# A two-block network on one core: which engine issues seven context weight loads inside the expert passes

### What does this kernel compute?

```python
def hierarchical_moe(x, w_group, w_expert, w13, w2):      # in each of the two layers of the first block
    ...                                                   # top group, top 2 experts of it, rows sorted by expert
    def expert_block(args):
        xb, e = args
        hcat = xb @ w13[e]                                # 1024 x 1024 per expert
        hid = jax.nn.silu(hcat[:, :EXPERT_FF]) * hcat[:, EXPERT_FF:]
        return hid @ w2[e]                                # 512 x 1024 per expert
    ...

def _layer(x, ctx, c, c_ctx, w_ada, ...):                 # second block; its first layer's context products
    ...                                                   # depend on ctx alone, not on the first block
    pc = hc @ (w_in if update_ctx else w_in[:, :KV_COLS])
    ...
```

### What was edited?

One condition more in the table that says which loads ScalarE issues: a context group is not in it any more. SyncE's loop issues every load that is not in the table, so the seven groups are now issued by SyncE, at their place in the order of use, after the same wait for the release of their slot (the down product). The expert blocks with slots freed by a down product, the token rows and the stores of results stay with ScalarE. No byte more or less is moved, and no product changes.

```diff
         earlier = {m: max(x for x in here if x < m and x % MOE_SLOTS == m % MOE_SLOTS) for m in here if m >= MOE_SLOTS}
-        behind_down = {m: last_use[x][1] for m, x in earlier.items() if last_use[x][0] == "down"}
+        behind_down = {m: last_use[x][1] for m, x in earlier.items() if last_use[x][0] == "down" and loads[m] not in CTX_GROUPS}
```

### Where does the old version spend its time?

How to read it: one execution, slowest core, us unless ns; L and a number is a source line. 1 busy time by engine, 2 the same in 40 slices (tenths; PEclk the granted TensorE clock), 3 DMA queues, 4 the chain that set the end, 5 groups by cost and what they waited for, 6 DMA issues and landing times. The chain is left out here.

```text
span 3635.7 us, 39836 instructions
## 1 busy us (share of the span) xinstructions
PE 3180.0 (87%) x16263; PEld 1626.0 (45%) x16263; DVE 992.3 (27%) x1987; ACT 769.3 (21%) x1581; POOL 249.9 (7%) x261
## 2 busy tenths in 40 slices
PE   8998997967688799878777777999989989999999
PEld 4447963333232344633232323455544435556444
DVE  2425633100000200733000003046620211176202
ACT  1412252100000100611000002434530012245200
POOL 0014410000000100010000001110000001100000
PEclk9999998988889899989888998999999999999999
DMA  6431434889979843238979996330112111121121
GB/s 202 171 122 58 203 114 161 371 350 424 400 315 392 307 151 143 43 105 348 426 328 382 397 427 248 92 85 15 50 58 72 67 46 41 45 46 47 47 80 48
DMA packets 186617, 675.39 MB, mean 186 GB/s; under 512 B 64420, under 2 KB 70818, under 8 KB 160192
## 3 DMA queue, kind: packets, MB, share of 16 engines
q1 hardware_dynamic: 153296, 494.35, 36.1%
q10 hardware_dynamic: 22688, 143.66, 9.7%
q0 software_dynamic: 10448, 34.77, 2.7%
HBM read 613.61 MB, written 63.05 MB: 186 GB/s over the span
## 5 line engine op out<-in xcount | busy, mean ns | idle before, releaser
L1728 PE MATMUL banks<-weight_ring,experts_xT 128*32 128x512 f32 (+1 forms) x2352 | 398.7, 617 | 54.6 <-DMA weight_ring<-in_moe_w 37.1
L2792 PE MATMUL banks<-weight_ring,cols 128*128 128x512 f32 x672 | 294.9, 601 | 15.5 <-PEq L2935 7.8
L1746 PE MATMUL banks<-weight_ring,experts_hT 128*32 128x512 f32 (+1 forms) x1184 | 215.7, 653 | 66.7 <-DMA weight_ring<-in_moe_w 65.7
L1728 PEld LDWEIGHTS banks<-weight_ring,experts_xT 128*32 128x32 f32 (+1 forms) x2352 | 115.4, 120 | 260.2 <-issue 241.8
L2792 PE MATMUL banks<-weight_ring 128*128 128x512 f32 x480 | 208.6, 596 | 5.8 <-PEq L2768 4.0
L2792 PEld LDWEIGHTS banks<-weight_ring,cols 128*128 128x128 f32 x672 | 129.0, 193 | 180.3 <-issue 180.3
L1728 PE MATMUL banks<-cols,experts_xT 128*32 128x512 f32 (+1 forms) x576 | 190.7, 611 | 0.9 <-DMA experts_slot<-in_moe_w 0.9
L3322 PE MATMUL banks<-cols,weight_ring 128*128 128x512 f32 x416 | 182.8, 592 | 2.1 <-PEq L291 2.1
L713 PE MATMUL banks<-cols,weight_ring 128*128 128x512 f32 x384 | 170.8, 601 | 1.1 <-PEq L291 1.1
L3037 ACT ACTIVATE pairs_p<-banks,pairs_low 128x768 f32<-128x768 f32 (+1 forms) x160 | 130.5, 815 | 177.5 <-DVE pairs_low L3093 88.1
L1765 DVE TENSOR_TENSOR experts_hid<-banks,experts_hid 128x512 f32<-128x512 f32 x32 | 22.1, 692 | 486.4 <-ACT experts_hid L1753 486.4
(11 more groups left out here) (473 smaller groups left out, 4523.7 us busy)
## 6 DMA issues: line engine op xcount, KB each, us to landing
weight_ring<-in_moe_w SPq DMA_DIRECT2D x97, 2048.0 KB, 16.2
weight_ring<-in_moe_w ACTq DMA_DIRECT2D x32, 2048.0 KB, 19.9
cols<-in_moe_w SPq DMA_DIRECT2D x30, 2048.0 KB, 19.5
weight_ring<-in_w_in SPq DMA_DIRECT2D x20, 2048.0 KB, 8.0
experts_slot<-in_moe_w SPq DMA_DIRECT2D x18, 2048.0 KB, 19.5
weight_ring<-in_w_ada SPq DMA_DIRECT2D x12, 2048.0 KB, 12.0
cols<-in_moe_w ACTq DMA_DIRECT2D x12, 2048.0 KB, 20.2
weight_ring<-in_a_w_in SPq DMA_DIRECT2D x8, 2048.0 KB, 11.9
```

The lines of the kernel that those rows point to most:

```text
L1728: mm = pe.matmul(bank[a:a + n, :], self.xT[:, 4 * part + k, a:a + n], slots(r, part)[:, k, c:c + 512], start=part == k == 0, stop=part == ...
L1746: mm = pe.matmul(self.out[c][a:a + n, :], self.hT[:, f, a:a + n], slots(r, 2)[:, f, c * 512:c * 512 + 512], start=f == 0, stop=f == 3)
L2792: mm = pe.matmul(ps[i % 8][0:u.shape[0], 0:u.shape[1]], u.lhs(w, k), u.rhs(w, k), start=k == 0, stop=k == u.kd - 1)
```

### How fast was the old version?

| what | value |
|---|---|
| time, median of 3 | 3640.68 us (3639.69 to 3647.47) |
| the profiled execution | 3637.51 us, span 3635.7 us |
| TensorE matmul busy | 3180.0 us, 87% of the span |
| ScalarE busy | 769.3 us, 21% |
| DMA issues of expert blocks by SyncE | 145 of 2048 KB, median 16.2 to 19.5 us to landing |
| DMA issues of expert blocks by ScalarE | 47 of 2048 KB, median 15.8 to 20.2 us |
| DMA issues of context groups by ScalarE | 6 of 2048 KB (medians 35.7, 56.9 and 29.4 us by the tile they land in), 1 of 1024 KB (6.8 us) |
| token rows by ScalarE | 28 of 512 KB, median 28.6 us |

### Did it help?

The edit saved 0.69% of the run time.

The changed kernel takes 3620.72 us (median of 4 runs, 3609.24 to 3624.91) against 3644.07 us of the kernel before in the same comparison. The ratio is 0.9931, with a 95% interval of 0.9901 to 0.996. The profiled execution spans 3614.8 us, against 3635.7 us. Repeated later beside an experiment, the same kernel had a ratio of 0.9923 (0.9897 to 0.9949).

A forecast was written before the change was run, and what follows sets the result against it. It took TensorE to be held by transfers in the expert passes, with transfer engines nearly full. 37 us returned less 13 us of new weight waits gave 24 us, from 3640.7 to 3617 us, range 3588 to 3644 us.

The forecast's parts named there:

- The token-row wait would fall from 92.8 to some 20 us: In the expert passes, TensorE's wait for token rows was to fall from 92.8 to some 20 us.
- The rows are late because they stand behind the group: Token rows wait in ScalarE's queue behind context groups; stretches behind the seven loads hold 85.4 of 92.8 us of waits.
- SyncE issues a group no later than ScalarE did: SyncE waits for the same slot release with little else to do; only one or two expert loads behind are delayed.
- ScalarE is held 23.08 us and SiLU starts 25.32 us late: At 721 us the token-row load behind the group holds ScalarE 23.08 us, making SiLU 25.32 us late; the change ends this.
- the slack of the transfer engines caps it at 37 us: Of 70 us saved, only the nearly full transfer engines' slack returns: 19 us near 1800 and 18 us at 1010.
- 13 us of new weight waits: SyncE's queue carries seven more groups ahead of its expert blocks, so 13 us is taken off the gain.
- The strongest way to the other side: Groups ahead of SyncE's expert blocks cost TensorE 12 us each, 84 against 70 us saved: 3655 us; slower had chance 0.11.

### Why was the prediction right in size, and where its steps failed?

The forecast was 3617 us, in 3588 to 3644 us, for a measured 3620.72 us. The main cause of the gain: the context groups (the seven loads that changed their issuer; all but the 1 MB one are 1024 runs of 2 KB each) landed far too late in ScalarE's queue. The three slowest took 57.4, 56.4 and 59.6 us from issue to landing, and in SyncE's queue they take 31.3, 18.6 and 33.4 us. The token rows in the queue behind them landed as late (58.2 us at 721 us), and the same pass needs both; after the change TensorE waited 20.6 us for token rows, not 92.8 us. It takes both the queue and the short runs: in SyncE's queue six of the seven land within 1.3 us of the same whether their runs are short or long, while in ScalarE's queue the three slowest gain 21 to 30 us from long runs. The seventh, `va`, goes the other way (20.8 us short, 9.4 us long in SyncE's queue; 9.8 us short in ScalarE's). With ScalarE as issuer and the groups read in runs of 16 KB (of other weights, as many bytes) the kernel took 3594.6 us, 46 us less than before.

- **The token-row wait would fall from 92.8 to some 20 us.** It fell to 20.6 us. That step held.
- **The rows are late because they stand behind the group.** Only half right. With the rows sent ahead of the group in ScalarE's queue, the row wait fell to 18.5 us, yet the kernel was slower (3650.8 us, ratio 1.0023), as TensorE then waited 85.6 us for the groups. The group and the rows were needed in the same pass and landed within 1.3 us of each other, and the wait was put down to the rows, which the program needs first. The group had to become earlier as well.
- **SyncE issues a group no later than ScalarE did.** That held for the first group: 720.08 us, where ScalarE issued it at 721.03 us.
- **ScalarE is held 23.08 us and SiLU starts 25.32 us late.** Wrong as a cost. The 25.32 us were idle time of ScalarE, not a delay of SiLU: SiLU starts at 744.81 us after the change and started at 744.69 us before. And with runs of 4 KB no token-row issue held ScalarE over 1.016 us while TensorE still waited 66.4 us for rows.
- **Not all of the stall comes back; the slack of the transfer engines caps it at 37 us.** That only part comes back held: 22.6 us net of 72.2 us. The cap was wrong. The long runs in ScalarE's queue gave 46 us with the same bytes; from 640 us to the last result store of layer 0 the engines' share was then 0.94, where it was 0.90 before. A share read in two stretches of slack is no bound, since it leaves out the rest of the passes.
- **13 us of new weight waits.** This term was mis-sized: the waits for expert weights rose by 32.9 and 7.0 us and those for groups by 9.7 us, 49.6 us in all. The return was put 35 us too low (37 for 72.2 us) and the new waits 37 us too low (13 for 49.6 us). That the two errors cancel, 22.6 us measured in waits against a forecast of 24 us, is luck.
- **The strongest way to the other side was groups standing ahead of SyncE's expert blocks, 84 us.** It exists, at no more than half that size: the waits for expert weights rose by 39.9 us. With long runs, where SyncE as issuer is 14 us slower than ScalarE, they are 30.4 us higher (172.5 for 142.1 us).

Why short runs land late in ScalarE's queue is argued, not seen in a packet's record. Landings grow with the number of packets (the group that ScalarE issues at about 721 us: 36.1 us with 128 runs, 49.5 us with 512, 57.4 us with 1024), SyncE's queue carries the expert blocks in long runs at the same time (2 MB as 144 packets, a group as 1040), and the kernel with seven expert blocks moved from ScalarE's queue to SyncE's in place of the groups took as long as before (ratio 0.9992). It was not that short runs take more of the transfer engines' time: the packets of ScalarE's queue took 9.7% of it with short runs and with long ones. Nor was it the place in memory that the long runs read: in SyncE's queue the first group took 31.3 us from one place and 30.6 us from the other. This fits two queues that take turns packet by packet, so that a queue of short packets gets a small share of the bytes. The Trainium skill, in "DMA: Bandwidth & Descriptors", section "Queues, rings and completion order", says that each transfer engine goes round between the queues that have work, a packet at a time. The three landings agree with that in their order; no run here shows the turns themselves. A group that landed in 9.8 us with short runs and in 9.6 us with long ones (`va`, ScalarE) shows that short runs are not slow by themselves. The same group with short runs in SyncE's queue, issued 1.9 us before an expert block of ScalarE, took 20.8 us, which fits the same account from the other side.

### What carries over to other kernels?

When a transfer lands late, compare its run length with that of the transfers in flight in the other queue, before its size: the same 2 MB took 57.4 us as short runs beside a queue of long ones and 31.3 us within that queue. If the layout can be chosen, long runs in the less loaded queue are worth more (46 us here, with other weights in the groups) than a move to the other queue (23 us). Before a wait is taken away, ask what else the same pass needs at that moment, and price the wait that ends next.

### What did the runs show of the hardware that was not expected?

- Landing time depended on the pair of queue and run length: 57.4, 49.5 and 36.1 us for 2, 4 and 16 KB runs in ScalarE's queue, but 31.3 and 30.6 us for 2 and 16 KB in SyncE's.
- Which engine issues a transfer changed when it landed. The Trainium skill, in "DMA: Bandwidth & Descriptors", section "Issuing engines are not separate DMA queues", says that transfers of all issuers share the 16 engines and that using several issuers only saves issue time. Here the choice of issuer changed the landing of one transfer by 26 us and the kernel by 23 us, so the measurement decides.
- A DMA issue that lasted 23.08 us delayed its engine's next work by some 1.2 us at most: without it, that work waited 24.13 us for TensorE.
- 22688 packets and 16416 packets for the same 143.66 MB took the same 9.7% of the transfer engines' time, while one 2 MB transfer among them landed after 57.4 or 36.1 us.
